# Last expert: the activation parts and expert 30's y copy placed right behind the first granule of the last down matrix

## The diff under test

On ScalarE the activation's high part and the copy of expert 30's y tile move from behind the fourth granule of the last down matrix to behind the first; granules 1 to 3 follow. On VectorE the activation's low part moves from behind the third granule's low part to behind the first's. No operation is added or taken away.

```diff
@@ ScalarE, one_pass, after the loop
                 sigmoid(n0 + NE - 1)
                 x_T_hi(c0 + NE)
-                for r in range(4):
-                    down_hi(n0 + NE - 1, r, last=True)
+                down_hi(n0 + NE - 1, 0, last=True)
                 act_T_hi(n0 + NE - 1)
                 take_y(n0 + NE - 2)
+                for r in range(1, 4):
+                    down_hi(n0 + NE - 1, r, last=True)
                 take_y(n0 + NE - 1, last=True)
@@ VectorE, one_pass, after the loop
-                for r in range(3):
+                down_lo(n0 + NE - 1, 0)
+                act_T_lo(n0 + NE - 1)
+                for r in range(1, 4):
                     down_lo(n0 + NE - 1, r)
-                act_T_lo(n0 + NE - 1)
-                down_lo(n0 + NE - 1, 3)
```

## The computation

```python
def expert_block(args):
    xe, e = args
    gu = xe @ w_gu[e] + b_gu[e]
    gate, up = gu[:, :D_FF], gu[:, D_FF:]
    gate = jnp.minimum(gate, SWIGLU_LIMIT)
    up = jnp.clip(up, -SWIGLU_LIMIT, SWIGLU_LIMIT)
    act = (up + 1.0) * gate * jax.nn.sigmoid(SWIGLU_ALPHA * gate)
    return act @ w_down[e] + b_down[e]
...
x = x + moe(rms_norm(x, g_ffn[i]), ...)
gate = jax.nn.sigmoid(rms_norm(x, g_ple[i]) @ w_ple_gate[i])
x = x + gate * (p[i] @ w_ple_proj[i])
```

## Baseline

| what | value |
|---|---|
| median of 3 runs | 1789.14 us (1785.8 to 1790.09) |
| the profiled execution | 1787.94 us, span 1786.1 us |
| busy share of the span: PE, DVE, ACT | 97%, 85%, 59% |
| low part of a down granule (L1554, VectorE), mean | 2.29 us |
| last down product: starts of neighbouring pairs of matmuls apart, at 1688 us and at 1694 us | 0.85 us, 0.46 us |
| granted TensorE clock 1679 to 1685, 1685 to 1691.5, 1691.5 to 1700.5 | 0.76, 0.50, 0.95 |
| gate products: starts of neighbouring matmuls apart, at 1728 us and at 1732 us | 0.43 us, 0.23 us |

### One profiled run, no edit

One profiled execution on the slowest core, in us unless ns is written; L12 is line 12 of the kernel. 1 busy time (PEld: TensorE's weight loads), 2 busy tenths in 40 slices (PEclk: granted clock), 3 DMA queues, 4 the chain that ended last, 5 costly groups with the idle time before them and its releaser, 6 DMA issues. The chain is left out here.

```text
span 1786.1 us, 22418 instructions
## 1 busy us (share of the span) xinstructions
PE 1726.3 (97%) x7801; PEld 1274.6 (71%) x7801; DVE 1525.9 (85%) x1245; ACT 1058.8 (59%) x811; POOL 186.0 (10%) x183
## 2 busy tenths in 40 slices
PE   7999989999987999999999999999999999999887
PEld 6888878878855777777777777777777777777546
DVE  4999998956446999999999999999999999999665
ACT  4222312354246777777777777777777777777434
POOL 1000000000010111111111111111211121112000
PEclk9999999999998999999999999999999999999869
DMA  5333322223475999999999999999999999998551
GB/s 176 96 102 97 94 71 71 71 73 103 182 275 207 345 373 364 374 366 373 369 372 367 372 362 379 366 375 358 373 369 375 361 372 363 375 361 340 198 208 48
DMA packets 110726, 485.63 MB, mean 272 GB/s; under 512 B 11496, under 2 KB 20672, under 8 KB 77344
## 3 DMA queue, kind: packets, MB, share of 16 engines
q1 hardware_dynamic: 102240, 464.88, 69.7%
q0 software_dynamic: 8320, 20.23, 3.5%
q10 hardware_dynamic: 128, 0.03, 0.0%
HBM read 477.10 MB, written 16.78 MB: 277 GB/s over the span
## 5 line engine op out<-in xcount | busy, mean ns | idle before, releaser
L1549 DVE TENSOR_TENSOR lo<-wslot,hi 128x2048 fp32r<-128x2048 f32 x256 | 574.3, 2284 | 22.1 <-ACT hi L1038 22.1
L1038 ACT CAST hi<-wslot 128x2048 fp32r<-128x2048 f32 x256 | 489.4, 1914 | 164.1 <-PE banks L752 112.2
L1554 DVE TENSOR_TENSOR lo<-wslot,hi 128x2048 fp32r<-128x2048 f32 x128 | 293.0, 2289 | 46.3 <-ACT hi L1047 46.3
L1047 ACT CAST hi<-wslot 128x2048 fp32r<-128x2048 f32 x128 | 245.1, 1915 | 112.9 <-PE banks L752 79.5
L752 PE MATMUL banks<-hi,xT_hi 128*96 128x512 f32 x896 | 244.7, 395 | 0.1
L752 PE MATMUL banks<-lo,xT_hi 128*96 128x512 f32 x896 | 243.2, 393 | 0.0
L752 PE MATMUL banks<-hi,xT_lo 128*96 128x512 f32 x896 | 243.2, 393 | 0.0
L899 ACT CAST whi<-raw 128x1024 fp32r<-128x1024 f32 x80 | 83.9, 1053 | 260.0 <-DMA raw<-in_w_in 199.5
L752 PEld LDWEIGHTS banks<-hi,xT_hi 128*96 128x96 f32 x896 | 145.4, 163 | 63.5 <-DVE lo L1549 1.5
L752 PEld LDWEIGHTS banks<-lo,xT_hi 128*96 128x96 f32 x896 | 145.3, 162 | 62.2
L752 PEld LDWEIGHTS banks<-hi,xT_lo 128*96 128x96 f32 x896 | 144.9, 162 | 61.8
(11 more groups left out here) (246 smaller groups left out, 2348.2 us busy)
## 6 DMA issues: line engine op xcount, KB each, us to landing
wslot<-in_w_gu SPq DMA_DIRECT2D x256, 1024.0 KB, 6.9
wslot<-in_w_down SPq DMA_DIRECT2D x128, 1024.0 KB, 7.6
raw<-in_w_in SPq DMA_DIRECT2D x40, 512.0 KB, 3.7
raw<-in_w_in SPq DMA_DIRECT2D x32, 256.0 KB, 3.1
yb<-y_rows SPq DMA_DIRECT2D x4, 2048.0 KB, 10.5
raw<-in_w_ret_out SPq DMA_DIRECT2D x8, 512.0 KB, 3.8
raw<-in_w_conv_out SPq DMA_DIRECT2D x8, 512.0 KB, 3.8
raw<-in_w_o SPq DMA_DIRECT2D x8, 512.0 KB, 3.7
```

The lines of the kernel that those rows point to most:

```text
L1038: nc.scalar.copy(hi[s % 4][:], wslot[s][:]).then_inc(gu_hi, 1)
L1047: nc.scalar.copy(hi[r][:], wslot[GU_SLOTS + r][:]).then_inc(dn_hi, 1)
L1549: V.tensor_tensor(lo[s][:], wslot[s][:], hi[s % 4][:].bitcast(F32), ALU.subtract).then_inc(gu_lo, 1)
L1554: V.tensor_tensor(lo[GU_SLOTS + r][:], wslot[GU_SLOTS + r][:], hi[r][:].bitcast(F32), ALU.subtract).then_inc(dn_lo, 1)
```

## Measured

About level: a run takes 0.39% less time than it did.

The kernel after takes 1779.74 us (median of 8, 1776.7 to 1782.24) against 1785.6 us (median of 8, 1783.62 to 1790.09) for the kernel before. The ratio is 0.9961 with a 95% interval of 0.9948 to 0.9973. Taken on 1785.6 us that is 7.0 us less, with 4.8 to 9.3 us inside the interval. The two medians themselves lie 5.9 us apart.

The account below looks back on a forecast made before the run. The prediction took a chain, not any engine's throughput, as the bound: TensorE stands 8.2 us before the last down product. The product's end gains 8.0 us; likeliest 1789.1 less 7.7, 1781.4 us, range 1777.8 to 1785.2.

Parts of the forecast that it names:

- the end of the product: Last down product on TensorE: forecast to end near 1692.4 instead of 1700.4, a gain of 8.0 us.
- The start: Last down product: TensorE starts at about 1680.0 instead of 1686.3, once y copy and VectorE's low part end by 1679.9.
- the end of expert 30's product: Ahead of the y copy: the banks were said to be full of expert 30's result by 1677.9.
- all three high parts behind it: ScalarE, granules 1 to 3 after the y copy: high parts forecast to end at 1681.8, 1683.7 and 1685.6.
- the short idle time should keep the clock: TensorE ahead of the last down product: an idle of 2 us should keep the clock the long one lost.
- the case that the clock fell all the same: Last down product at the fallen clock: it ends near 1693.5, a gain of 6.9 us.
- The wait for granule 1: Inside the last down product: TensorE waits 1.4 us for granule 1, then about keeps step.
- The y copy of expert 31: After the product: needs expert 30's scatter, landing about 1690.2; if gate weights delay it to some 1695, gain 5 us only.
- The feared slow case: Shifted tail: clock back one gate product later, 48 matmuls costing 9.6 us against 8.0 gained, 1790.7 us; slower given 0.03.
- The total: Whole kernel: 1789.1 less 7.7, likeliest 1781.4 us; chance 0.82 of faster by over 0.3%.

## Afterwards

### Why the prediction was right

**The main cause.** The last expert's down product starts 6.33 us sooner, because the activation's two parts and the copy that empties expert 30's y banks no longer stand behind the parts of later granules (the 1 MB pieces of the down matrix, 0 to 3). Counted from the start of TensorE's turn (transpose) of the activation, the first matmul came at 2.71 us instead of 9.04 us, and the end of the product at 15.33 us instead of 23.14 us, 7.81 us sooner. By the times the kernel is 7.0 us faster (ratio 0.9961, 0.9948 to 0.9973; medians 1785.6 and 1779.74 us). The rest of the gain is the TensorE clock that the shorter idle time kept, 2.74 us, less a new wait of 1.2 us inside the product.

**Both engines and the y copy are needed.** The prediction took the start as the later of the y copy and VectorE's low part. With ScalarE's reordering alone the product ended 0.43 us later than before (1787.06 us, ratio 1.0004), since VectorE's low part of the activation then stood behind two weight granules. With VectorE's alone it ended 0.15 us later (1788.47 us, ratio 1.0008). With both but the y copy put back behind granule 3 it ended only 0.40 us earlier (1787.59 us, ratio 1.0006), the first matmul now released by that copy. With the full change the end is at 15.33 us, and these three have it at 23.57, 23.29 and 22.74 us, so each leaves out what the gain needs. None of the three can be told from the kernel before by its time, and shifts of 0.15 to 0.43 us in single profiles are as small as what the landing of the last weight varies by (5.40 to 5.75 us after the start of the turn).

**The start.** Forecast was a start 2.7 us after the turn began (1680.0 against 1677.28 us); 2.71 us was measured. The durations of the kernel before held for the moved operations: 0.80, 1.01 and 0.96 us. In the kernel before ScalarE sat idle on weight DMAs for 0.66 and 1.21 us, ahead of the high parts of granules 2 and 3, while the activation lay ready in its banks:

```profile
1679.57 1.90 ACT L1047 CAST hi<-wslot 128x2048 fp32r<-128x2048 f32 x1 [0.66 <-DMA wslot<-in_w_down]
1682.68 1.90 ACT L1047 CAST hi<-wslot 128x2048 fp32r<-128x2048 f32 x1 [1.21 <-DMA wslot<-in_w_down]
```

The 1.03 us ahead of granule 1's high part lay before the turn, and that high part had begun at 1677.02, so it was already under way when the activation was ready at 1678.1. The prediction had ScalarE free to choose the activation at 1678.1 and make all three high parts behind it, and it put the end of expert 30's product at 1677.9 where its last matmul ends at 1677.4; neither changes the forecast. ScalarE kept program order all the while. The Trainium skill, page "TensorE: Matmul & The Clock Gate", section "Architectural detail: the array is 16× 32×32, not 1× 128×128", says that ScalarE and VectorE are strict first in, first out, and this trace agrees: the 0.79 us operation ran at 1684.48, 6.4 us after its input was ready, behind the high parts of granules 1 to 3.

**The clock.** The prediction said that the short idle time should keep the clock, and it did. The clock was 1.00 through the product after, against 0.50 for its first 5.2 us before. How much that is worth was measured apart: with 30 unused matmuls put into the old gap of the kernel before the start stayed (9.16 us) and the product fell from 14.08 to 11.34 us, a gain of 2.74 us (1784.53 us, ratio 0.9989, 0.9978 to 1.0000). The forecast's own figures, 14.1 us less four granules at 2.77 us, make it 3.0 us. For the case that the clock fell all the same, the prediction had the product end near 1693.5 and not 1692.4 us. That is too mild: the 14.08 us that the product took with the fallen clock, counted from the forecast start at 1680.0, end at 1694.1 us. No run had the early start with the fallen clock. The Trainium skill, page "TensorE: Matmul & The Clock Gate", section "What's actually happening", says that the array's clock is throttled by default and that activity releases it; the trace agrees, as filling the gap was enough to hold it.

**The wait for granule 1.** The prediction charged 1.4 us for it (its own figures, 1684.1 less 1682.8, give 1.3). In the kernel after, the first matmul of granule 1 came 4.04 us after the product's first (1682.31 to 1686.35 us); where the old gap was filled, with nothing to wait for, it came 2.85 us after. So the wait cost 1.19 us, and granules 2 and 3 kept step: from granule 1 on the product took 8.58 us, and 8.51 us where nothing waited. The terms are then 6.33 + 2.74 - 1.19 = 7.88 us, against 7.81 us measured and 8.0 us forecast for the end of the product.

**What did not bite.** The y copy of expert 31 has to find expert 30's scattered rows landed. From the end of the earlier copy they took 10.4 us (1682.17 to 1692.56 us), against 10.3 us before. The loading of the gate weights ran beside them for longer: the DMA share of that stretch was 1.00 after and 0.76 before. The timeline of GpSimd after:

```profile
1683.07 0.94 POOL L1231 DMA_INDIRECT y_rows<-yr,idx_s  x1 [27.10 <-ACT yr L1072]
1692.56 0.18 POOL L1228 COPY idx_s<-asg_tab 96x1 uint32<-96x1 uint32 x1 [8.55 <-DMA y_rows<-yr,idx_s]
```

That is 2.4 us ahead of the product's end at 1694.93 us, which is all the slack left there. The feared slow case, the clock coming back a whole gate product (48 matmuls) later in the tail, did not come either: the clock came back in the same product, 30.2 us after the copy of expert 31's y tile began, against 29.5 us before, which is two matmuls later (from the 13th to the 15th). From the copy of expert 31's y tile to the end the kernel takes 85.47 us after and 85.68 us before, so the tail moved as a block.

**The total.** Forecast was 1781.4 us, from 1789.14 us less 7.7 us; measured was 1779.74 us. That they lie within 1.7 us is in part luck, as two errors of opposite sign stand in it: the base, a median of three, was 3.5 us above the 1785.6 us of eight runs, and the gain between the medians was 5.9 us, 1.8 us less than forecast. By the ratio the gain is 7.0 us, 0.7 us less than forecast, which the interval of 4.8 to 9.3 us covers. In the two profiles the time from the start of the turn to the end of the span fell by 8.0 us (108.82 to 100.80 us), 0.3 us more than forecast. The mechanism itself rests on the stage times and on the kernels with only part of the change.

### What to carry to other kernels

Where an engine works in program order, list for each wait of the bottleneck engine what stands ahead of its releaser on every engine in the chain. Here moving the releasers forward paid only when all of them were moved, and each half measured alone looked worthless. At the end of a pipeline, where a product has nothing to hide behind, put what starts it ahead of what only feeds its later steps. Price the idle time of TensorE together with what the lost clock adds to the work behind it, and compare stages from a common event ahead of the change, as the profiles here reached that event up to 3.3 us apart.

### What the runs showed of the hardware that was not expected

The lost clock had a high price for one gap: 8.2 us of idle time added 2.74 us to the 11.34 us product behind it, whereas 1.42 us of idle time (the filled gap) and 1.88 us (the kernel after) left the clock at 1.00. The price did not grow with the gap: 8.98 us of idle time, where only ScalarE's order was changed, was followed by a product of 13.73 us, and 7.83 us, where only the y copy stayed late, by one of 14.06 us. At the high clock two neighbouring matmuls of this product start 0.231 us apart (16 of them in the 3.70 us from 1693.29 to 1696.99 us before, granted clock 1.00), at the low clock 0.426 us (10 in the 4.26 us from 1687.29 to 1691.55 us):

```profile
1687.29 1.05 PE L772 MATMUL banks<-lo,actT_hi 128*96 128x512 f32 x2
1691.55 0.98 PE L772 MATMUL banks<-hi,actT_hi 128*96 128x512 f32 x2
1693.29 0.63 PE L772 MATMUL banks<-hi,actT_hi 128*96 128x512 f32 x2
1696.99 0.62 PE L772 MATMUL banks<-hi,actT_lo 128*96 128x512 f32 x2
```

The Trainium skill, page "TensorE: Matmul & The Clock Gate", section "Wait — 56ns, not 53.3ns?", gives 215.7 ns from start to start at the high clock and 426.7 ns at the low one, for 512 columns. The 426.7 ns agree with this trace; at the high clock the trace shows 231 ns, 15 ns more, and here the measurement decides.
